# Rows of decay sums and write strengths: by TensorE products, or by a transfer from device memory

## The diff under test

`g` and beta, which are kept as columns for all heads, are transposed once, in the third head of the first mixer, copied to SBUF and written to device memory by GpSimd. In each head of the second mixer GpSimd then issues two transfers that read one row of 640 values to all 128 partitions. The products `G` and `B` and one `fill(3)` between them go, and the readers take SBUF in place of `pair(6)`.

```diff
 def mixers_gpsimd(g):
-    g.wait_ge(*dve0.after("gkm"))
+    g.wait_ge(*dve0.after("gbrow"))
+    g.dma_start(rows_dram, token_rows).then_inc(sem("rows_sent"), 16)
+    g.wait_ge(sem("rows_sent"), 16)
+    rv = rows_dram.rearrange("(t h) (k p) -> k h t p", h=B_R, k=2)
     for r in range(B_R):
         g.wait_ge(*(b_pe.after(f"o.{r - 1}") if r else a_dve.after(f"y.{A_R - 1}")))
-        g.tensor_copy(t5(b_la), head_col(q_la, r)).then_inc(*b_pool.did(f"la.{r}"))
-        g.tensor_copy(t5(b_be), head_col(q_beta, r)).then_inc(*b_pool.did(f"be.{r}"))
+        g.dma_start(t5(b_gr), rv[0, r].unsqueeze(0).broadcast_to([P, NTP, P])).then_inc(sem("decay_rows"), 16)
+        g.dma_start(t5(b_br), rv[1, r].unsqueeze(0).broadcast_to([P, NTP, P])).then_inc(sem("beta_rows"), 16)
...
# TensorE, first mixer
+                if r == 2:
+                    t.wait_ge(*dve0.after("gl"))
+                    t.wait_ge(*a_dve.after("S3.1"))
+                    t.transpose(bank(7)[0:20, 0:P], q_g, ident)
+                    t.transpose(bank(7)[0:20, P:2 * P], q_beta, ident).then_inc(*pe0.did("gbrow"))
...
# TensorE, each head of the second mixer
                 through("b", "q", r)
-                t.wait_ge(*b_pool.after(f"la.{r}"))
-                t.wait_ge(*(b_dve.after(f"y1.{r - 1}") if r else a_dve.after(f"y1.{A_R - 1}")))
-                for c in range(NTP):
-                    mm = t.matmul(pair(6)[:, c * P:(c + 1) * P], b_la[:, c * P:(c + 1) * P], inc, start=True, stop=True)
-                mm.then_inc(*b_pe.did(f"G.{r}"))
-                fill(3)
                 t.wait_ge(*b_act.after(f"kk.{r}"))
...
                 fill(3)
-                t.wait_ge(*b_pool.after(f"be.{r}"))
-                t.wait_ge(*b_dve.after(f"dif.{r}"))
-                t.wait_ge(*b_act.after(f"eg.{r}"))
-                for c in range(NTP):
-                    mm = t.matmul(pair(6)[:, c * P:(c + 1) * P], b_be[:, c * P:(c + 1) * P], ident, start=True, stop=True)
-                mm.then_inc(*b_pe.did(f"B.{r}"))
                 through("b", "v", r)
...
# ScalarE
-                a.activation(b_eg, pair(6)[:, P:], ACT.Exp).then_inc(*b_act.did(f"eg.{r}"))
+                a.activation(b_eg, b_gr[:, P:], ACT.Exp).then_inc(*b_act.did(f"eg.{r}"))
...
# VectorE
+                        if r == 2:
+                            v.wait_ge(*pe0.after("gbrow"))
+                            v.tensor_copy(token_rows, bank(7, 2 * P)[0:20]).then_inc(*dve0.did("gbrow"))
...
-                v.wait_ge(*b_pe.after(f"G.{r}"))
-                tt(b_dve, f"dif.{r}", t5(b_es), t5(pair(6)), head_col(q_g, r), ALU.subtract)
+                v.wait_ge(sem("decay_rows"), 16 * r + 16)
+                tt(b_dve, f"dif.{r}", t5(b_es), t5(b_gr), head_col(q_g, r), ALU.subtract)
...
-                v.wait_ge(*b_pe.after(f"B.{r}"))
+                v.wait_ge(sem("beta_rows"), 16 * r + 16)
                 v.wait_ge(*b_dve.after(f"kn.{r}"))
-                v.scalar_tensor_tensor(b_kb, pair(6), -1.0, b_kf, ALU.mult, ALU.mult).then_inc(*b_dve.did(f"kb.{r}"))
+                v.scalar_tensor_tensor(b_kb, b_br, -1.0, b_kf, ALU.mult, ALU.mult).then_inc(*b_dve.did(f"kb.{r}"))
```

More of the change, by code:

```diff
@@ L208, in hybrid_trunk @@
         gkT = sb("gkT", [24, TOK])
-        pe0 = Steps(sem("setup_pe"), ["um", "u0", "rows"] + [f"u{i}" for i in range(1, NT)] + ["small", "cols", "gcol"])
+        pe0 = Steps(sem("setup_pe"), ["um", "u0", "rows"] + [f"u{i}" for i in range(1, NT)] + ["small", "cols", "gcol", "gbrow"])
         act0 = Steps(sem("setup_act"), ["lnm", "rsm", "ln0", "rs0", "sq1", "ln1", "rs1", "ln2", "rs2", "sq3", "ln3", "rs3",
@@ L214, in hybrid_trunk @@
                                         "u1", "u2", "u3", "lbm", "lbs", "lb", "om", "lbf", "lnf", "pad", "sm", "smm", "dt",
-                                        "sp", "nea", "la0", "beta", "gkm", "g", "gl", "bg", "dk"])
+                                        "sp", "nea", "la0", "beta", "gkm", "g", "gl", "gbrow", "bg", "dk"])
         xv = x[0].rearrange("(i p) d -> p i d", p=P)
@@ L490, in hybrid_trunk @@
                               each(r - 1, ["ss"] if r else []) +
-                              each(r, ["G", "ssk", "B", "KK", "ssq", "N", "kT", "QK", "vT"] + b_levels_pe + ["nw"] + chain + ["o"])] +
+                              each(r, ["ssk", "KK", "ssq", "N", "kT", "QK", "vT"] + b_levels_pe + ["nw"] + chain + ["o"])] +
                      each(B_R - 1, ["ss"]))
@@ L504, in hybrid_trunk @@
                       each(B_R - 1, ["y1", "y"]))
-        b_pool = Order("b_pool", [x for r in range(B_R) for x in each(r, ["la", "be"])])
         def both(names):
@@ L556, in hybrid_trunk @@
         b_g, b_eg, b_qg, b_qk = (w.take(SEQ) for _ in range(4))
-        b_la, b_be = b_s, b_n
+        b_gr, b_br = b_s, b_n
+        token_rows = gates[0:20, NB * KD - 1, 0:2 * P]
+        rows_dram = nc.dram_tensor("token_rows", [20, 2 * P], F32).ap()
         w = Area(WORK)
@@ L742, in mixers_tensor @@
                         t.wait_ge(*a_act.after(f"vc.{r}"))
-                        if r == 1:
-                            t.wait_ge(*dve0.after("gl"))
+                        if r in (1, 2):
+                            t.wait_ge(*dve0.after("gl" if r == 1 else "gbrow"))
                         t.transpose(bank(6)[0:META, 0:P], a_eke[:, 0:META], ident)
@@ L787, in mixers_tensor @@
                 t.wait_ge(*b_act.after(f"qq.{r}"))
+                t.wait_ge(*(b_dve.after(f"y1.{r - 1}") if r else a_dve.after(f"y1.{A_R - 1}")))
                 sums(pair(6)[:, 0:512], b_vn[:, 0:512])
@@ L1310, in mixers_vector @@
                 tt(b_dve, f"Ub.{r}", t5(b_e), t5(b_e), over(ident, NTP), ALU.add)
-                v.wait_ge(*b_pe.after(f"G.{r}"))
+                v.wait_ge(*b_act.after(f"eg.{r}"))
                 convolve("v", cv, wide(0), r)
```

## The computation

```python
beta = jnp.transpose(jax.nn.sigmoid(beta_in) * valid, (0, 2, 1))
log_a = jnp.transpose(-jnp.exp(a_log) * jax.nn.softplus(decay_in + dt_bias), (0, 2, 1))
...
g = jnp.cumsum(_to_chunks(log_a[..., None])[..., 0], axis=-1)
bc = _to_chunks(beta[..., None])[..., 0]
decay = _masked_exp(g[..., :, None] - g[..., None, :], causal)
a_mat = jnp.where(strict, bc[..., :, None] * jnp.einsum('nbhtd,nbhsd->nbhts', kc, kc) * decay, 0.0)
...
o = (jnp.einsum('bhcd,bhde->bhce', q_ * jnp.exp(g_)[..., None], S)
     + jnp.einsum('bhts,bhse->bhte', qk_, v_new))
```

## Baseline

| what | value |
|---|---|
| median of three runs | 1297.34 us (1293.59 to 1300.56) |
| the profiled execution | 1301.54 us, its span 1299.7 us |
| TensorE matmul busy | 1154.7 us, 89% |
| VectorE busy | 472.1 us, 36% |
| ScalarE busy | 285.6 us, 22% |
| GpSimd busy | 57.2 us, 4% |
| from 260 to 530 us (second mixer): TensorE busy | 253.42 us of 270 |
| the same stretch: VectorE, ScalarE, GpSimd busy | 136.37, 80.77, 5.54 us |
| the same stretch: granted TensorE clock, share of full | 0.99 |

### Its profile

One profiled execution on the slowest core, in us unless ns is written; L12 is line 12 of the kernel. 1 busy time (PEld: TensorE's weight loads), 2 busy tenths in 40 slices (PEclk: granted clock), 3 DMA queues, 4 the chain that ended last, 5 costly groups with the idle time before them and its releaser, 6 DMA issues.

```text
span 1299.7 us, 13737 instructions
## 1 busy us (share of the span) xinstructions
PE 1154.7 (89%) x5410; PEld 722.1 (56%) x5410; DVE 472.1 (36%) x954; ACT 285.6 (22%) x540; POOL 57.2 (4%) x66
## 2 busy tenths in 40 slices
PE   7999999989999999999899899998994878878881
PEld 5666676756767667675645564443454534444440
DVE  3536345274462644634222421222235211111114
ACT  2533425141331422412212210500000001111112
POOL 0000000000000000000000000000000111111110
PEclk9999999999999999999989999999995889888895
DMA  9212222110111201111111110710821799999975
GB/s 277 64 52 57 69 54 65 50 48 17 49 38 28 65 17 50 33 33 49 49 33 33 49 49 1 268 55 12 315 92 39 267 416 411 380 416 404 402 263 208
DMA packets 113879, 171.41 MB, mean 132 GB/s; under 512 B 8726, under 2 KB 90855, under 8 KB 105507
## 3 DMA queue, kind: packets, MB, share of 16 engines
q1 hardware_dynamic: 100818, 131.19, 29.7%
q10 hardware_dynamic: 8080, 31.00, 6.3%
q0 software_dynamic: 4928, 8.50, 1.9%
HBM read 166.47 MB, written 12.58 MB: 138 GB/s over the span
## 4 chain that ended last, share of the span: by engine, by line
PE 76%; DMA 10%; DVE 8%; ACT 3%; issue 2%; POOL 1%; SPq 0%; POOLq 0%; DVEq 0%; ACTq 0%
PE ps L654 21%; DMA gates<-normed_tokens,gates 9%; PE ps L651 7%; PE ps L679 7%; PE ps L652 7%; PE ps L1520 6%; PE ps L668 4%; PE ps L1546 4%; PE ps L1847 4%; DVE arena L1135 3%; PE ps L1840 2%; PE ps L1834 2%; PE ps L683 2%; POOL expert_results L1808 1%; PE ps L1538 1%
## 5 line engine op out<-in xcount | busy, mean ns | idle before, releaser
L654 PE MATMUL ps<-arena 128*128 128x512 f32 x672 | 320.0, 611 | 0.7 <-ACT arena L1100 0.7
L654 PEld LDWEIGHTS ps<-arena 128*128 128x128 f32 x672 | 122.1, 195 | 114.7 <-issue 111.9
L651 PE MATMUL ps<-arena 128*128 128x264 f32 x416 | 130.4, 396 | 8.2 <-DVE arena L1135 6.9
L652 PE MATMUL ps<-arena 128*128 128x264 f32 x416 | 129.0, 392 | 0.0
L1840 PE MATMUL ps<-arena,gates 128*64 128x256 f32 x1024 | 118.2, 384 | 1.5 <-DVE gates L1954 1.5
L1135 DVE TENSOR_TENSOR arena<-arena 128x512 f32<-128x512 f32 (+6 forms) x186 | 86.8, 511 | 71.0 <-ACT arena L962 52.7
L679 PEld LDWEIGHTS ps<-arena 128*128 128x128 f32 x696 | 82.2, 191 | 41.7 <-DVE arena L1339 18.6
L1840 PEld LDWEIGHTS ps<-arena,gates 128*64 128x64 f32 x1024 | 74.5, 140 | 55.0 <-issue 22.3
L679 PE MATMUL ps<-arena 128*128 128x128 f32 x696 | 92.0, 282 | 3.6 <-DVE arena L1339 1.9
L668 PEld LDWEIGHTS ps<-arena 128*128 128x128 f32 (+1 forms) x544 | 69.7, 192 | 38.5 <-issue 23.4
L651 PEld LDWEIGHTS ps<-arena 128*128 128x128 f32 x416 | 76.0, 195 | 23.4 <-issue 13.3
(11 more groups left out here) (286 smaller groups left out, 1073.8 us busy)
## 6 DMA issues: line engine op xcount, KB each, us to landing
arena<-in_w_in SPq DMA_DIRECT2D x68, 512.0 KB, 3.9
arena<-in_expert_w_gate SPq DMA_DIRECT2D x32, 1024.0 KB, 8.8
arena<-in_expert_w_up SPq DMA_DIRECT2D x32, 1024.0 KB, 12.9
arena<-in_expert_w_down ACTq DMA_DIRECT2D x28, 1024.0 KB
arena<-in_w_branch SPq DMA_DIRECT2D x8, 768.0 KB, 5.0
arena<-in_w_out SPq DMA_DIRECT2D x1, 4096.0 KB, 12.9
arena<-in_expert_w_down SPq DMA_DIRECT2D x4, 1024.0 KB
arena<-expert_results SPq DMA_DIRECT2D x8, 512.0 KB, 7.0
```

The lines of the kernel that those rows point to most:

```text
L651: t.matmul(dst[:, 0:HALF], wt, uT[:, k, 0:HALF], start=(k == 0), stop=(k == KD - 1))
L652: mm = t.matmul(dst[:, HALF:], wt, uT[:, k, HALF:], start=(k == 0), stop=(k == KD - 1))
L654: mm = t.matmul(dst, wt, uT[:, k, META:], start=(k == 0), stop=(k == KD - 1))
```

## Forecast, written ahead of the run

The prediction took TensorE, nearly always busy in the second mixer's heads, as the bound, with most removed time lost waiting for the squares of k. Sum: -3 × 1.6 + 2, about -3 us, so 1294.5 us, range 1288 to 1301.

## On the chip

New time over old: 1.0074, so slower.

The changed kernel took 1308.8 us (median of six runs, 1303.43 to 1310.47), the kernel before 1298.95 us beside it: ratio 1.0074, 95% interval 1.0043 to 1.0105. The change costs 5.6 to 13.6 us, where about 3 us of gain were forecast. The profiled execution of after took 1303.43 us, at the fast end of its runs, and that of before 1301.54 us, at the slow end of its own. The two spans therefore show only 1.9 us of the difference, and the second mixer has to be compared by itself.

The account below looks back on a forecast made before the run.

Parts of the forecast that it names:

- 10.2 us of TensorE products: Second mixer, four heads: ten products per head removed, two groups of 1.28 us each, 10.2 us of TensorE time.
- the wait for the squares of k: Second mixer, each head: TensorE's wait for ScalarE before the sums of squares, claimed to grow from 1.72 to about 3.8 us.
- the transfer would be in time in the later heads: Second mixer: 328 KB of rows, issued at the head's release (337.79), should land before VectorE begins to idle at 346.83.
- The gain of the later heads: Second mixer, last three heads: about 0.5 us each behind the sums of squares, 1.6 us with the transposes' wait ended.
- the sum: Whole kernel: three later heads gaining 1.6 us each and 2 us lost in the first, about -3 us.
- A loss of 1 to 2 us: Second mixer, first head: slack for the row transfer is short, estimated to cost 1 to 2 us.
- The strongest contrary case of the prediction: Second mixer: transfer and squares 3 us late in every head, ending near 1307 us; slower by over 0.5% had 0.09.
- The end of a 1.1 us wait: Second mixer, later transposes in a head: VectorE about 1.9 us ahead should end TensorE's 1.1 us wait.

## Looking back

### Why the prediction was wrong, and where it was right

In each head TensorE waits for ScalarE's squares of the k channels and then sums them; the products of k with itself come after that. The main cause of the measured loss: the edit also takes three steps of the input projection from the place where TensorE waits for these squares, and it runs them after the wait. With these steps alone put back, and the transfers left as they were, the changed kernel took 1292.18 us, 0.9941 of the kernel before; with the same steps moved behind the wait in the kernel before and nothing else changed, that kernel took 1316.81 us, 1.0135. The second cause is a transfer that lands too late in the first head; with the rows loaded ahead as well as the steps back the time was 1286.59 us, 0.9899. As differences of ratios: the steps 0.0133, or 17 us, and the late rows 0.0042, or 5.5 us, against a gain of 13 us that the change makes without the two.

Right:

- The prediction said that 10.2 us of TensorE products would go. Its busy time fell by 9.9 us, and once the two losses are mended the kernel is faster by the 10.2 us and a little more.
- The prediction said that the wait for the squares of k would grow to 3.8 us a head, because the squares depend on VectorE and ScalarE and come only 1.9 us earlier. It was 3.7 us in each of the three later heads.
- The prediction said that the transfer would be in time in the later heads. Only one wait for it shows, in the first head. The margin was smaller than thought, though: in the second head the first row landed 7.0 us after its issue, and its reader came 8.8 us after it.

Wrong:

- The gain of the later heads. The prediction had VectorE 1.88 us earlier and 1.28 us of products gone, against 2.7 us of steps behind the sums: "the head gains 1.88 + 1.28 - 2.7, about 0.5 us". That priced the steps at the full clock. After 3.66 us of idleness TensorE ran them at 1.2 GHz in the second head: a pair of matmuls took 1.09 us in place of 0.61, and the granted clock was 0.83 over 10 us, so 1.7 us were lost. From the head's release to the products of k with itself the head took 23.1 us in place of 22.0, a loss of 1.1 us where 0.5 us of gain were forecast. This term was missing from the sum. It is new in the second and third head, which became 1.4 and 1.1 us longer. In the fourth the kernel before had run at 0.83 already, after 2.08 us of idleness, and that head became 0.9 us shorter.
- "A loss of 1 to 2 us" in the first head, which took the landing time from the weight blocks (512 KB in 3.9 us). The rows' transfer, 320 KB, landed 7.0 to 7.8 us after its issue. VectorE waited 4.96 us for it, TensorE's wait for the squares was 12.02 us, and the first head became 5.0 us longer. The strongest contrary case of the prediction had the lateness in every head; it came in one.
- The end of a 1.1 us wait of TensorE late in each head, at the transposes of v, which were to profit from VectorE being 1.9 us ahead. It stayed at 4.4 us over four heads. VectorE itself idles for earlier transposes of TensorE (1.28 us before, 2.11 after), so a lead does not reach that far. This is read from the waits; with the three steps put back, and no idle time of VectorE at the products of k with itself, the wait was still 4.4 us.

Together: the sum had the first head 2 us longer and the three others 1.6 us shorter each; they became 5.0 us longer, 1.4 and 1.1 us longer, and 0.9 us shorter. That the steps would run behind the wait was foreseen, and their 2.7 us were in the sum; the slow clock, a landing as late as 7.8 us and the wait that stayed were not.

What is left open: these differences add up to the 6.6 us by which the mixer is longer in one profile of each kernel, while the medians differ by 9.85 us with an interval of 5.6 to 13.6. Whether the remaining 3 us are real was not settled.

### What to carry to other kernels

When products ahead of a wait go away, ask what else filled that wait, and keep enough filler there: work ahead of a fixed wait is free, and the same work behind it is paid for. If TensorE's idle time grows, price the matmuls after it at both levels of its clock, and count the slow one as a loss only where the kernel before kept the full one. A transfer that replaces a product needs its issue put earlier than its longest landing time, in the first round above all; a buffer of its own made that possible here.

### What the runs showed of the hardware that was not expected

A transfer that GpSimd issues, which reads one row of 2.5 KB from device memory to all 128 partitions in pieces of 512 bytes, took 7.0 to 7.8 us from issue to landing in the changed kernel, and the second of each pair 8.6 to 9.6 us. A block of weights that is 1.6 times as large, issued by SyncE in the same stretch of the kernel before, landed in 3.8 us. From the size of the row's transfer the Trainium skill's fit for one transfer from GpSimd ("DMA: Bandwidth & Descriptors", Anatomy of one DMA — SWDGE (gpsimd) path), 2.0 us and the bytes at 436 GB/s, would give an estimate of 2.8 us. The trace does not agree with that for this shape, and the 7.0 us decide. Small pieces alone are not the reason, as a weight block comes in 512-byte pieces too. Nor does a weight block on the way explain it: with the rows loaded ahead, one was issued 4.5 us before the next block and still took 6.6 us. What is left is the issuer, the repeated reading of one row, and that the two rows of a head were always issued together; none of these was tried by itself. The block that was issued with the rows of the first head landed in 5.4 us in place of 3.8; no matmul waited for it.
